# Experts' down product: weights stationary in a loop, output transposed back for the scatter

## Chip, cores and metric

One core of a Trainium2 chip runs one program: the whole network below in one launch, in float32. The metric is device time in microseconds. TensorE multiplies into PSUM (eight banks of 128 partitions x 512 floats), VectorE and ScalarE copy out of PSUM and do the elementwise work, SyncE (SP) issues the transfers of the weights. A matmul holds a stationary operand of up to 128 columns (a weight load) while the moving operand streams past.

## What is computed

Two blocks of two layers each over 256 tokens of width 1024. Nearly all of it is outside this change. The change is in the last part, a mixture of eight experts of which each token takes two:

```python
def moe_ffn(u, w_router, w13, w2):
    logits = (t @ w_router).astype(jnp.float32)
    top_val, top_idx = lax.top_k(logits, TOP_K)
    top_w = jax.nn.softmax(top_val, axis=-1)
    out = jnp.zeros_like(t)
    for e in range(N_EXPERTS):
        gate_e = jnp.sum(jnp.where(top_idx == e, top_w, 0.0), axis=-1)
        out = out + gate_e[:, None] * swiglu(t, w13[e], w2[e])
```

with `swiglu(x) = (silu(gate) * up) @ w2`, `gate, up = split(x @ w13)`. Model width D = 1024 (DT = 8 tiles of P = 128), hidden width 2816 (FT = 22 tiles), S = 256 tokens. Everything outside the experts (attention, convolution, mLSTM, S5, norms) stands in the same program before them; a layer norm and the store of the result come after.

## The kernel before

Activations lie transposed, features on the partitions: `h[:, k, :]` is tile k of 128 features for all tokens. The weights of the whole network go through `ring`, three slots per partition, filled by SP in the order of use: SP waits until a slot's last use is done (`chunk_done[slot]`), issues one transfer, and TensorE waits for it to land (`chunk_in[slot]`). Waits on semaphores are counted ahead by a `Plan`: each stage says how many chunks it uses and how often it fills and frees each PSUM bank (`full0` to `full7`, `free0` to `free7`), and a `Place` gives the count at any point of a loop. The class `Sides` is the entry of the experts' down product in that plan; the change replaces it.

The experts are a loop of eight on every engine. On TensorE each iteration loads the number of tokens that chose the expert and branches: at most 96 (`NARROW`), then `expert(e, 96)`, else `expert(e, 256)`. Both branches are stored one behind the other, the narrow one first; the loop's end stands behind the wide one. One expert, in TensorE's order:

- gather: two transposes of the gates (L1110), then eight products (L1117) that pick the expert's tokens out of `h_tok` by the one-hot matrix `sel`, into banks 4 to 7; ScalarE and VectorE copy them to `h` (L1470, L2368).
- up product (`up_rounds`, L1093): a loop of four rounds; a round is 11 groups of 8 products in three chunks (2, 2 and 1.5 MB), weights stationary, 96 token columns moving. With few tokens each 128x128 weight tile is used as two halves of 64 columns. ScalarE's silu (L1477) and VectorE's product (L2378) write `mid`, the hidden values, transposed.
- down product (L1136): tokens stationary (`mid[:, k, 0:96]`), 512 columns of `w2` moving, in two sides of 512 output columns, each side 22 products into one bank, in three chunks of 8, 7 and 7 tiles (2, 1.75 and 1.75 MB). The result lies with tokens on the partitions, as the scatter wants it. Per side VectorE copies bank to `y_pos` (L2384); ScalarE copies the second list of tokens (L1482), which only the wide branch fills.
- scatter (L1152): eight products of `y_pos` with `gate_sel` into banks 4 to 7, which VectorE scales and adds to `x` (L2389).

While it runs, VectorE prepares the next expert's `sel` (`pick`). SP's side is `stream_rounds` and `stream_sides` (L576, L585).

Of the kernel before, what the change touches and what calls it, by code (L numbers as in the profile page):

```python
# [133 lines left out]
class Sides:  # L134
# [4 lines left out]
    def __init__(self, edges, source):  # L139
        self.source, self.edges, self.parts = source, edges, len(edges) - 1  # L140

    def counts(self):
        return {"chunk": 2 * self.parts, "of " + self.source: 2, **{f"free{b}": 1 for b in range(LIN)}}
# [27 lines left out]
def stages():  # L171
# [57 lines left out]
        "upE": Rounds(4, (4, 4, 3), DT, "up_e"), "downE": Sides((0, 8, 15, 22), "down_e"),  # L229
        "scatter": uses(b4=2, b5=2, b6=2, b7=2),  # L230
# [134 lines left out]
def build(nc, dram, out, periods):  # L365
    plan = Plan()
    with ExitStack() as ctx:
# [101 lines left out]
        y_pos = flat(52, 8).rearrange("p (t n) -> p t n", t=TT)  # L469
        w_router = flat(60, 1)[:, 0:DT * NE].rearrange("p (k n) -> p k n", n=NE)  # L470
# [70 lines left out]

        def gathered(f):

            b = LIN + f % LIN
            return b, f // LIN + (1 if b == BANKS - 1 else 0)

        @block.sync
        def _(sp):
# [29 lines left out]
            def stream_sides(p):  # L578
                down = p.what
                for side in range(2):  # L580
                    src = dram[down.source][p.of("of " + down.source, side)]
                    for part, (lo, hi) in enumerate(zip(down.edges, down.edges[1:])):
                        slot, use = p.slot(side * down.parts + part)
                        sp.wait_ge(chunk_done[slot], use + 1)
                        sp.dma_start(ring[:, slot, 0:(hi - lo) * 512], src[:, lo * 512:hi * 512]).then_inc(chunk_in[slot], 16)  # L585

            for part, times in stages():
                names = [n for n in part if not isinstance(plan.stage[n], (dict, Made))]
                if not names:
                    continue  # L590
                if "upE" in names:
                    with sp.Fori(0, times) as e:
                        stream_rounds(place("upE", e))
                        stream_sides(place("downE", e))
# [15 lines left out]
        def _(pe):  # L610
# [57 lines left out]
            def mean(p):  # L668
# [10 lines left out]
                else:  # L679
                    for k in range(DT):  # L680
                        b = LIN + k % LIN
# [418 lines left out]
            def expert(e, width):  # L1100
# [24 lines left out]
                for b in range(LIN):  # L1125
                    if b not in [bank_of for _, bank_of, _, _ in late] or b < lists:
                        pe.wait_ge(bank_free[b], reads(p, b))
                for side in range(2):
                    for part, (first, last) in enumerate(zip(down.edges, down.edges[1:])):
                        slot = chunk_landed(p.slot(side * down.parts + part))  # L1130
                        if side == 0 and part == down.parts - 1:
                            for _, b, _, _ in late:
                                pe.wait_ge(bank_free[b], reads(p, b))
# [8 lines left out]
                y_side = lambda b: reads(p, b) + 1  # L1142
                p_out = place("scatter", e)
                pe.wait_ge(bank_free[7], reads(place("gather", e), 7, 0) + 1)
                for f in range(DT):
                    b, side = LIN + f % LIN, f // LIN
                    if f % LIN == 0:
                        for n in range(lists):
                            pe.wait_ge(bank_free[2 * side + n], y_side(2 * side + n))
# [27 lines left out]
        def _(act):  # L1177
# [287 lines left out]
            for e in steps.loop("expert", NE):  # L1465
# [12 lines left out]
                p = place("downE", e)  # L1478
                for side in range(2):
                    slot, use = p.slot((side + 1) * p.what.parts - 1)  # L1480
                    act.wait_ge(chunk_done[slot], use + 2)
                    act.activation(y_pos[:, 1, side * 512:(side + 1) * 512], bank(2 * side + 1),  # L1482
                                   ACT.Copy).then_inc(bank_free[2 * side + 1], 1)
# [9 lines left out]
        def _(dve):  # L1493
# [866 lines left out]
            def one_expert(e, between=None):  # L2360
# [19 lines left out]
                p = place("downE", e)  # L2380
                for side in range(2):
                    slot, use = p.slot((side + 1) * p.what.parts - 1)
                    dve.wait_ge(chunk_done[slot], use + 2)
                    dve.tensor_copy(y_pos[:, 0, side * 512:(side + 1) * 512], bank(2 * side)).then_inc(bank_free[2 * side], 1)  # L2384
                p = place("scatter", e)
                for f in range(DT):
                    b = LIN + f % LIN
# [151 lines left out]
def layout(a):  # L2539
# [39 lines left out]
        "down_e": cat([by_row(w) for w in a["moe_w2_2"][0]]),  # L2579
# [34 lines left out]
```

## Time and profile before

| | us |
|---|---|
| median of three runs | 3320.36 (3319.56 to 3325.61) |
| profiled execution, its own time | 3328.38 |
| its span, first to last instruction | 3326.6 |
| TensorE busy | 3142.5 (94% of the span) |
| VectorE, ScalarE busy | 1015.2, 490.2 |
| bytes moved by transfers | 732.27 MB, mean 220 GB/s |

A run's time is what the device needs for the program. The profile is one execution, with times in microseconds from its first instruction; its span and what lies around it make that execution's own time. The eight experts run from 2446.8 us to 3306 us. TensorE's matmuls are pipelined and their ends are modelled, so a mean length of a matmul overlaps its neighbours: the pace is the length of a stretch divided by its count. Code that TensorE runs is itself brought by a transfer queue, named "instruction" in the profile.

### The profile page before, as it was taken

The page shows a single profiled execution, that of the slowest core. Times are in us where ns is not written, and L with a number is a line of the kernel's source. Part 1 is how long each engine was busy: PE and PEld are TensorE (multiplying, and loading weights), DVE is VectorE, ACT ScalarE, POOL GpSimd, SP SyncE. Part 2 cuts the span into 40 slices and gives each one's busy share as a digit, 9 for nine tenths or more (in the row PEclk, how much of TensorE's full clock was granted, in tenths as well). Part 3 has the DMA queues.
Part 4 walks back from the last instruction along what each step waited for, and adds up shares of the span by engine and source line. Part 5 has one row for each costly group of instructions (what it writes and reads, how often), then busy time and mean ns, then how long its engine had stood idle before and what let it go on. Part 6 is the DMA issues. An engine that isn't in the chain of part 4 may idle for free.

```text
span 3326.6 us, 56334 instructions
## 1 busy us (share of the span) xinstructions
PE 3142.5 (94%) x24052; PEld 2632.1 (79%) x24053; DVE 1015.2 (31%) x2232; ACT 490.2 (15%) x1116; POOL 15.6 (0%) x27
## 2 busy tenths in 40 slices
PE   5999999999999999999999978997789999999998
PEld 4888888888888888888888757886676787668875
DVE  5213322330230222424016354377431121121112
ACT  1001022110100101211001301015330011101111
POOL 0000000000000000000000000000000000000000
PEclk8999999999999999999999989998899999999999
DMA  8645634464374473436436336750347988888885
GB/s 339 255 165 215 235 131 172 146 244 171 137 288 179 177 266 140 171 127 253 171 141 248 115 130 246 286 212 26 130 182 272 357 317 316 312 345 339 325 313 215
DMA packets 55480, 732.27 MB, mean 220 GB/s; under 512 B 6609, under 2 KB 6793, under 8 KB 10805
## 3 DMA queue, kind: packets, MB, share of 16 engines
q1 hardware_dynamic: 51364, 716.68, 56.4%
q0 software_dynamic: 3984, 13.74, 1.2%
q8 instruction: 94, 1.54, 0.2%
q14 instruction: 38, 0.30, 0.0%
HBM read 729.31 MB, written 4.23 MB: 221 GB/s over the span
## 4 chain that ended last, share of the span: by engine, by line
PE 82%; DMA 9%; DVE 5%; issue 2%; ACT 1%; SPq 0%; DVEq 0%; ACTq 0%
PE psum L653 50%; PE psum L1093 11%; PE psum L1136 9%; DMA ring<-in_up_dram 3%; PE psum L640 3%; PE psum L711 3%; DMA ring<-in_up_e_dram 2%; DVE ring L1511 2%; DMA ring<-in_down_e_dram 1%; PE psum L1117 1%; DVE work L1497 1%; PE psum L1152 1%; DMA ring<-in_w_gates_dram 1%; DMA ring<-in_w_qk_dram 1%; PE psum L693 1%
## 5 line engine op out<-in xcount | busy, mean ns | idle before, releaser
L653 PE MATMUL psum<-h_t,ring 128*128 128x256 f32 x5888 | 1289.4, 381 | 26.0 <-DMA ring<-in_up_dram 14.6
L653 PEld LDWEIGHTS psum<-h_t,ring 128*128 128x128 f32 x5888 | 1121.1, 191 | 192.8 <-issue 34.9
L653 PE MATMUL psum<-work,ring 128*128 128x256 f32 x2752 | 603.8, 382 | 16.8 <-DMA ring<-in_m_out_dram 7.6
L653 PEld LDWEIGHTS psum<-work,ring 128*128 128x128 f32 x2752 | 526.8, 192 | 92.0 <-DMA ring<-in_m_out_dram 8.2
L1093 PE MATMUL psum<-h_t,ring 128*64 128x96 f32 x11264 | 473.0, 246 | 6.9 <-DMA ring<-in_up_e_dram 6.8
L1093 PEld LDWEIGHTS psum<-h_t,ring 128*64 128x64 f32 x11264 | 468.3, 137 | 10.8 <-issue 8.6
L1136 PE MATMUL psum<-ring,work 128*96 128x512 f32 x704 | 304.3, 593 | 1.8 <-DMA ring<-in_down_e_dram 1.8
L1511 DVE SCALAR_TENSOR_TENSOR ring<-ring,cond 128x1024 f32<-128x1024 f32 x240 | 279.2, 1221 | 9.6 <-DMA ring<-in_ada_dram 8.5
L1136 PEld LDWEIGHTS psum<-ring,work 128*96 128x96 f32 x704 | 114.0, 163 | 186.4 <-issue 182.6
L1574 DVE TENSOR_TENSOR work<-work,psum 128x256 f32<-128x256 f32 (+1 forms) x118 | 49.7, 421 | 626.1 <-PE psum L653 611.2
L2378 DVE TENSOR_TENSOR work<-work,psum 128x256 f32 x176 | 74.1, 421 | 400.7 <-PE psum L1093 400.7
L1214 ACT ACTIVATE work<-psum 128x256 f32<-128x256 f32 x118 | 44.9, 382 | 741.3 <-PE psum L653 741.3
L1615 DVE SCALAR_TENSOR_TENSOR x_t<-psum,mod,x_t 128x256 f32<-128x256 f32 x56 | 27.1, 484 | 335.9 <-PE psum L653 335.9
L640 PE MATMUL psum<-work,ring 128*128 128x257 f32 x448 | 101.3, 384 | 26.5 <-DVE work L1625 26.4
L640 PEld LDWEIGHTS psum<-work,ring 128*128 128x128 f32 x448 | 85.8, 192 | 40.4 <-issue 27.6
L2384 DVE COPY work<-psum 128x512 f32<-128x512 f32 x16 | 11.1, 692 | 284.4 <-PE psum L1136 284.4
L1482 ACT ACTIVATE work<-psum 128x512 f32<-128x512 f32 x16 | 9.6, 597 | 539.9 <-PE psum L1136 539.9
L1477 ACT ACTIVATE work<-psum 128x256 f32 x176 | 65.8, 383 | 132.4 <-PE psum L1093 132.3
L711 PE MATMUL psum<-ring,h_t 128*128 128x256 f32 x384 | 83.4, 380 | 0.9 <-DMA ring<-in_w_v_dram 0.9
L1228 ACT ACTIVATE h_t<-x_t 128x256 f32<-128x256 f32 x56 | 22.6, 415 | 413.7 <-DVE x_t L1615 410.6
L711 PEld LDWEIGHTS psum<-ring,h_t 128*128 128x128 f32 x384 | 72.8, 190 | 11.5 <-issue 1.7
L1497 DVE TENSOR_TENSOR work<-work 128x1024 f32<-128x1024 f32 (+2 forms) x87 | 59.9, 729 | 3.3 <-issue 2.0
(339 smaller groups left out, 1558.4 us busy)
## 6 DMA issues: line engine op xcount, KB each, us to landing
ring<-in_up_e_dram SPq DMA_DIRECT2D x64, 2048.0 KB, 7.6
ring<-in_ada_dram SPq DMA_DIRECT2D x60, 2048.0 KB, 7.8
ring<-in_up_dram SPq DMA_DIRECT2D x55, 2048.0 KB, 8.1
ring<-in_down_e_dram SPq DMA_DIRECT2D x32, 1792.0 KB, 8.8
ring<-in_down_dram SPq DMA_DIRECT2D x20, 2816.0 KB, 9.6
ring<-in_up_e_dram SPq DMA_DIRECT2D x32, 1536.0 KB, 8.5
ring<-in_down_e_dram SPq DMA_DIRECT2D x16, 2048.0 KB, 8.9
ring<-in_w_qk_dram SPq DMA_DIRECT2D x12, 2048.0 KB, 8.7
```

The source lines that it names most:

```text
L640: mm = pe.matmul(psum[:, b * 512:b * 512 + S + 1], ring[:, slot, (m * DT + k) * P:(m * DT + k + 1) * P], raw[:, k, :], start=(k == 0), sto ...
L653: mm = pe.matmul(half(b), w, moving(k, j * lin.groups + m), start=(k == 0), stop=(k == depth - 1))
L693: mm = pe.matmul(half(6), ones[:, :], h[:, k, :], start=(k == 0), stop=(k == DT - 1))
L711: mm = pe.matmul(half(b), h[:, k, t * P:(t + 1) * P], ring[:, slot, k * 512 + n * S:k * 512 + (n + 1) * S], start=(k == 0), stop=(k == DT ...
L1093: mm = pe.matmul(half(b)[lo:hi, 0:width], w[:, lo:hi], h[:, k, 0:width], start=(k == 0), stop=(k == lin.depth - 1))
L1136: mm = pe.matmul(bank(2 * side + n)[0:slots(n), :], mid[:, k, n * P:n * P + slots(n)], ring[:, slot, (k - first) * 512:(k - first + 1) * 512],
L1214: act.activation(buf[:, m // 2, :], half(b), func).then_inc(bank_free[b], 1)
L1477: act.activation(mid[:, at(i, lin.groups, n), :], half(b), ACT.Silu).then_inc(bank_free[b], 1)
L1497: dve.tensor_tensor(o, a, b, op).then_inc(dve_done, steps.one())
L1511: e = dve.scalar_tensor_tensor(w, w, 1.0, cond[:, :], ALU.mult, ALU.mult, accum_out=col)
L1574: dve.tensor_tensor(o, buf[:, m // 2, :], half(b), ALU.mult).then_inc(bank_free[b], 1)
L2378: dve.tensor_tensor(o, o, half(b), ALU.mult).then_inc(bank_free[b], 1)
```

## The change

The experts' down product takes the form of the up product: `w2` is stationary, `mid` moves. The eight output blocks of 128 features are made in a loop of four rounds of two blocks; a block is 22 products, each in two halves of 64 columns in the narrow branch. A round's weights (44 tiles) come in three transfers of 15, 15 and 14 tiles, about 1 MB each, so an expert has 12 transfers of down weights where it had 6. The two blocks of a round go to banks 3 and 0. ScalarE copies each block (128 features x 256 columns) to `y_out`. The result now lies with features on the partitions, so a new stage `turn` transposes the eight blocks back on TensorE, four to a bank (banks 4 and 5, and 6 and 7 for a second list), after which VectorE copies to `y_pos` as before, and ScalarE copies the second list. The scatter goes to banks 0 to 3 instead of 4 to 7, and the last layer norm waits for those. The order of `w2` in memory follows (`by_tile` instead of `by_row`).

```diff
-class Sides:
+class Blocks:
+    def __init__(self, rounds, groups, depth, edges, source):
+        self.rounds, self.groups, self.depth, self.edges, self.source = rounds, groups, depth, edges, source
+        self.banks = [(LIN - 1 + m) % LIN for m in range(groups)]
...
-        "upE": Rounds(4, (4, 4, 3), DT, "up_e"), "downE": Sides((0, 8, 15, 22), "down_e"),
-        "scatter": uses(b4=2, b5=2, b6=2, b7=2),
+        "upE": Rounds(4, (4, 4, 3), DT, "up_e"), "downE": Blocks(4, 2, FT, (0, 15, 30, 2 * FT), "down_e"),
+        "turn": {"turned": 2, "free4": 1, "free5": 1, "free6": 1, "free7": 1},
+        "scatter": uses(b0=2, b1=2, b2=2, b3=2),
...
+        y_out = tiles(72, DT)
...
-            def stream_sides(p):
+            def stream_blocks(p):
                 down = p.what
-                for side in range(2):
+                with sp.Fori(0, down.rounds) as i:
+                    src = dram[down.source][p.of("of " + down.source, 0, i, 1)]
+                    for c, (lo, hi) in enumerate(zip(down.edges, down.edges[1:])):
+                        slot, use = p.slot(c, i)
                         sp.wait_ge(chunk_done[slot], use + 1)
-                        sp.dma_start(ring[:, slot, 0:(hi - lo) * 512], src[:, lo * 512:hi * 512]).then_inc(chunk_in[slot], 16)
+                        sp.dma_start(ring[:, slot, 0:(hi - lo) * P], src[:, lo * P:hi * P]).then_inc(chunk_in[slot], 16)
...
-                        b = LIN + k % LIN
+                        b = k % LIN
                         pe.wait_ge(bank_free[b], reads(p, b) - 1 + k // LIN)
...
-                for side in range(2):
-                    for part, (first, last) in enumerate(zip(down.edges, down.edges[1:])):
-                        slot = chunk_landed(p.slot(side * down.parts + part))
-                        for n in reversed(range(lists)):
-                            for k in range(first, last):
-                                mm = pe.matmul(bank(2 * side + n)[0:slots(n), :],
-                                               mid[:, k, n * P:n * P + slots(n)],
-                                               ring[:, slot, (k - first) * 512:(k - first + 1) * 512],
-                                               start=(k == 0), stop=(k == FT - 1))
-                        mm.then_inc(chunk_done[slot], 1)
+                columns = ((0, P // 2), (P // 2, P)) if width <= NARROW else ((0, P),)
+                with pe.Fori(0, down.rounds) as i:
+                    for n in range(down.groups * FT):
+                        m, k = n // FT, n % FT
+                        b = down.banks[m]
+                        if k == 0:
+                            pe.wait_ge(bank_free[b], reads(p, b, 0, i, 1))
+                        if n == FT - len(late):
+                            for _, late_b, _, _ in late:
+                                pe.wait_ge(bank_free[late_b], reads(p, late_b))
+                        if n in down.edges:
+                            first = n
+                            slot = chunk_landed(p.slot(down.edges.index(n), i))
+                        w = ring[:, slot, (n - first) * P:(n - first + 1) * P]
+                        for lo, hi in columns:
+                            mm = pe.matmul(half(b)[lo:hi, 0:width], w[:, lo:hi], mid[:, k, 0:width],
+                                           start=(k == 0), stop=(k == FT - 1))
+                        if n + 1 in down.edges:
+                            mm.then_inc(chunk_done[slot], 1)
+                        elif k == FT - 1:
+                            mm.then_inc(bank_full[b], 1)
+
+                p_turn = place("turn", e)
+                for f in range(DT):
+                    b, side = down.banks[f % 2], f // LIN
+                    pe.wait_ge(bank_free[b], reads(p, b, f // 2) + 1)
+                    for n in range(lists):
+                        into = LIN + side + 2 * n
+                        if f % LIN == 0:
+                            pe.wait_ge(bank_free[into], reads(p_turn, into))
+                        mm = pe.transpose(bank(into)[0:slots(n), f % LIN * P:(f % LIN + 1) * P],
+                                          y_out[:, f, n * P:n * P + slots(n)], ident[:, :])
+                    if f % LIN == LIN - 1:
+                        mm.then_inc(signal["turned"], 1)
...
-                    b, side = LIN + f % LIN, f // LIN
+                    b, side = f % LIN, f // LIN
...
+                for f in range(DT):
+                    b = p.what.banks[f % 2]
+                    act.wait_ge(*block_end(p, f % 2, f // 2))
+                    act.activation(y_out[:, f, :], half(b), ACT.Copy).then_inc(bank_free[b], 1)
+                p = place("turn", e)
                 for side in range(2):
-                    act.wait_ge(chunk_done[slot], use + 2)
-                    act.activation(y_pos[:, 1, side * 512:(side + 1) * 512], bank(2 * side + 1),
+                    act.wait_ge(signal["turned"], p.of("turned", side + 1))
+                    act.activation(y_pos[:, 1, side * 512:(side + 1) * 512], bank(LIN + 2 + side),
...
-                    dve.tensor_copy(y_pos[:, 0, side * 512:(side + 1) * 512], bank(2 * side)).then_inc(bank_free[2 * side], 1)
+                    dve.wait_ge(signal["turned"], p.of("turned", side + 1))
+                    dve.tensor_copy(y_pos[:, 0, side * 512:(side + 1) * 512], bank(LIN + side)).then_inc(bank_free[LIN + side], 1)
...
-        "down_e": cat([by_row(w) for w in a["moe_w2_2"][0]]),
+        "down_e": cat([by_tile(w, 2) for w in a["moe_w2_2"][0]]),
```

## Rows read from the trace of the kernel before

**Rows 1.** The page: busy times of the engines, and the queue of instructions.

```profile
PE 3142.5 (94%) x24052; PEld 2632.1 (79%) x24053; DVE 1015.2 (31%) x2232; ACT 490.2 (15%) x1116; POOL 15.6 (0%) x27
...
q8 instruction: 94, 1.54, 0.2%
```

**Rows 2.** Stretches: PE, PEld, DVE, ACT, POOL busy (instructions), PEclk, DMA share, GB/s.

```profile
2446.80:2560.80 114.00, 106.09 (x1546) 81.19 (x1546) 22.99 (x58) 14.79 (x31) 0.00 (x0) 0.96 0.79 305
...
2778.70:2884.20 105.50, 104.08 (x1546) 79.42 (x1546) 17.71 (x43) 14.80 (x31) 0.00 (x0) 1.00 0.85 328
...
2556.40:2566.60 10.20, 5.71 (x27) 5.72 (x28) 1.54 (x3) 1.15 (x3) 0.00 (x0) 0.50 0.02 4
```

**Rows 3.** TensorE in order of time: start, length, line, count [idle before].

```profile
2438.26 1.53 PE L1048 MATMUL psum<-ident,h_t 128*128 128x128 f32 x12
...
2560.89 0.68 PE L1110 MATMUL psum<-ident,work 128*128 128x128 f32 x2 [6.57 <-issue]
...
2567.52 44.26 PE L1093 MATMUL psum<-h_t,ring 128*64 128x96 f32 x1056
...
2782.67 44.03 PE L1093 MATMUL psum<-h_t,ring 128*64 128x96 f32 x1056
...
2842.17 38.01 PE L1136 MATMUL psum<-ring,work 128*96 128x512 f32 x88
2880.01 3.62 PE L1152 MATMUL psum<-work 96*128 96x256 f32 x16
2884.28 0.43 PE L1110 MATMUL psum<-ident,work 128*128 128x128 f32 x2 [0.64 <-DVE x_t L2389]
...
2888.18 35.05 PE L1093 MATMUL psum<-h_t,ring 128*64 128x96 f32 x832
...
2993.93 59.01 PE L1093 MATMUL psum<-h_t,ring 128*64 128x96 f32 x1408
```

**Rows 4.** Two stretches within up products, columns as in rows 2.

```profile
2798.00:2812.00 14.00, 14.00 (x344) 13.95 (x340) 0.00 (x0) 5.01 (x11) 0.00 (x0) 1.00 0.99 391
...
2888.10:2948.00 59.90, 59.47 (x1411) 58.76 (x1409) 9.27 (x22) 10.92 (x25) 0.00 (x0) 1.00 0.87 338
```

**Rows 5.** Groups of instructions, whole kernel: busy, mean ns | idle before, releaser.

```profile
L1093 PE MATMUL psum<-h_t,ring 128*64 128x96 f32 x11264 | 473.0, 246 | 6.9 <-DMA ring<-in_up_e_dram 6.8
...
L2384 DVE COPY work<-psum 128x512 f32<-128x512 f32 x16 | 11.1, 692 | 284.4 <-PE psum L1136 284.4
L1477 ACT ACTIVATE work<-psum 128x256 f32 x176 | 65.8, 383 | 132.4 <-PE psum L1093 132.3
```

**Rows 6.** All engines in order of time at the end of expert 3's down product.

```profile
2880.22 0.69 DVE L2384 COPY work<-psum 128x512 f32<-128x512 f32 x1 [18.19 <-PE psum L1136]
2880.35 0.33 SPq L576 DMA_DIRECT2D ring<-in_up_e_dram  x1
```

**Rows 7.** Transfers by line: count, KB each, median us from issue to landing.

```profile
ring<-in_up_e_dram SPq DMA_DIRECT2D x64, 2048.0 KB, 7.6
...
ring<-in_m_v_dram SPq DMA_DIRECT2D x2, 1024.0 KB, 4.8
```

**Rows 8.** A stretch of straight code, columns as in rows 2.

```profile
620.00:885.00 265.00, 263.59 (x1218) 230.81 (x1218) 60.33 (x140) 21.21 (x48) 0.00 (x0) 1.00 0.49 186
```

**Rows 9.** Transfer queues of the same stretch: packets, MB, share.

```profile
q8 instruction: 10, 0.16, 0.2%
```

**Rows 10.** Transfer queues from 2380 to 2562 us.

```profile
q8 instruction: 8, 0.13, 0.3%
```

**Rows 11.** Transfer queues from 2562 us to the end, all of them.

```profile
q1 hardware_dynamic: 18256, 237.51, 80.7%
q14 instruction: 1, 0.01, 0.0%
```

**Rows 12.** Transfer queues from 887 to 1750 us, second pass of the layer loop.

```profile
q8 instruction: 33, 0.54, 0.3%
```

**Rows 13.** Transfer queues from 2554.3 to 2561 us.

```profile
q8 instruction: 2, 0.03, 1.8%
```

More of the change, by code:

```diff
@@ L131, in counts @@
         return c
-class Sides:
-    def __init__(self, edges, source):
-        self.source, self.edges, self.parts = source, edges, len(edges) - 1
+class Blocks:
+    def __init__(self, rounds, groups, depth, edges, source):
+        self.rounds, self.groups, self.depth, self.edges, self.source = rounds, groups, depth, edges, source
+        self.banks = [(LIN - 1 + m) % LIN for m in range(groups)]
     def counts(self):
-        return {"chunk": 2 * self.parts, "of " + self.source: 2, **{f"free{b}": 1 for b in range(LIN)}}
+        c = {"chunk": self.rounds * SLOTS, "of " + self.source: self.rounds}
+        for b in self.banks:
+            c[f"free{b}"] = self.rounds
+        for b in self.banks[:-1]:
+            c[f"full{b}"] = self.rounds
+        return c
 class Made:
@@ L540, in round_end, with block_end @@
             return bank_full[b], products(p, b, k + after * p.what.per_full[b], i, p.what.per_full[b])
+        def block_end(p, m, i):
+            if m == p.what.groups - 1:
+                slot, use = p.slot(SLOTS - 1, i)
+                return chunk_done[slot], use + 2
+            b = p.what.banks[m]
+            return bank_full[b], products(p, b, 0, i, 1)
         def gathered(f):
@@ L593, in _ @@
                         stream_rounds(place("upE", e))
-                        stream_sides(place("downE", e))
+                        stream_blocks(place("downE", e))
                 elif times > 1:
@@ L1478, in _ @@
                 p = place("downE", e)
+                for f in range(DT):
[3 more added lines that the diff above has]
+                p = place("turn", e)
                 for side in range(2):
[L1480 to L1483 removed]
+                    act.wait_ge(signal["turned"], p.of("turned", side + 1))
+                    act.activation(y_pos[:, 1, side * 512:(side + 1) * 512], bank(LIN + 2 + side),
+                                   ACT.Copy).then_inc(bank_free[LIN + 2 + side], 1)
             layer_norm(place("ln3"))
@@ L2379, in one_expert @@
                 pick(at(e, 1, 1))
-                p = place("downE", e)
+                p = place("turn", e)
                 for side in range(2):
-                    slot, use = p.slot((side + 1) * p.what.parts - 1)
-                    dve.wait_ge(chunk_done[slot], use + 2)
-                    dve.tensor_copy(y_pos[:, 0, side * 512:(side + 1) * 512], bank(2 * side)).then_inc(bank_free[2 * side], 1)
+                    dve.wait_ge(signal["turned"], p.of("turned", side + 1))
+                    dve.tensor_copy(y_pos[:, 0, side * 512:(side + 1) * 512], bank(LIN + side)).then_inc(bank_free[LIN + side], 1)
                 p = place("scatter", e)
                 for f in range(DT):
-                    b = LIN + f % LIN
+                    b = f % LIN
                     dve.wait_ge(bank_full[b], products(p, b, f // LIN))
```

13 lines of the change are left out of this document (2 added, 11 removed).

## The prediction, made blind

> **What bounds the kernel now.** I read the page's busy times first: TensorE is busy 94% of the span [rows 1], so a change counts through TensorE's own time or through its waits. Then the stretches of the experts [rows 2]: the first takes 114.0 us, an undisturbed one 105.5 us with TensorE busy for 104.1; the reader is to see how little is idle. The order of TensorE's work [rows 3] fills those 105.5 us: gather 3.9, up product 59.5 (2782.67 to 2842.17), down product 38.0, scatter 3.6, and 0.6 ahead of the next gather, waiting for VectorE's last sum. Third, the ring. An expert's weights are 33 MiB, 34.6 MB; its stretch shows 328 GB/s [rows 2], the best one 391 GB/s at a DMA share of 0.99 [rows 4]. The up product consumes 22 MiB, 23.1 MB, in 59.0 us when it waits for nothing [rows 3]: 391 GB/s as well. It lives on a lead; the slower down product (11.5 MB in 38.0 us, 303 GB/s) is where the ring catches up. Fourth, one row stands out: after expert 0 TensorE sat idle 6.57 us ahead of L1110 on "issue", that is on nothing the profile shows; after expert 3 the same place cost 0.64 us [rows 3].
>
> **The products.** Removed: 88 matmul records of 128x512 per expert, 38.0 us [rows 3]. Added: 4 rounds x 2 blocks x 22 depths x 2 halves = 352 products of L1093's form (128x64 weights, 96 columns), which are two records each there (11264 for 8 x 704 products [rows 5]): 704 records. One costs 59.01 / 1408 = 41.9 ns [rows 3]. Operands, halves and widths are those of L1093, so I take this: 29.5 us. Gain 8.5 us per expert, 68.1 in eight.
>
> **The tail.** Before, the scatter starts as the last down matmul ends [rows 3]: side 0 was copied long ago, and side 1's copy, 0.2 us after the end [rows 6], runs beside the scatter. After, the last block has to be copied by ScalarE (383 ns for 128x256 [rows 5]), transposed, and copied again. Blocks 0 to 6 are copied during the loop: a block lasts 3.7 us, and ScalarE is busy for 14.8 us of an expert's 105.5 [rows 2], so they cost 0. A transpose is one record; 12 took 1.53 us, 0.13 each [rows 3]. Side 0: four transposes 0.5, a hand-over of 0.2, VectorE's copy 0.69 [rows 5], a hand-over of 0.2: the scatter starts 1.6 us after the last product. Side 1's copy follows 0.7 us behind, within the 1.8 us of the scatter's first half, and costs 0; without that cover 0.7. Behind this wait of TensorE are queued the scatter, VectorE's sums and the next gather, so the 1.6 counts in full. Bounds: 0.9 (one copy and one hand-over) to 3.0 (both sides' copies in a row). In eight: +12.8. The scatter now uses banks 0 to 3 and no longer holds the gather's; that may return up to 0.3 of the 0.64 us, which I leave at 0.
>
> **The ring.** Down weights come in 12 pieces of about 1 MB instead of 6 of up to 2 MB. SP's twelve issues of 0.33 us [rows 6] are 4 us in 30, and nothing else is on its queue. A slot's round: its products 2.5 us (60 records), 0.3 until SP issues (the last product ends at 2880.02, the issue is at 2880.35 [rows 3, 6]), and 4.8 until 1 MB has landed [rows 7]: 7.6, against the 7.5 that three slots' products take, so 0.1 per round, 0.4 per expert. Overlap stretches the landing: 2 MB take 7.6 us [rows 7], 2.2 over what 391 GB/s needs. Lower bound 0; upper, if the 338 GB/s of an up product's stretch [rows 4] were all there is: 34.6 MB take 102.4 us against the 97.8 of TensorE's new chain (105.5 − 0.8 − 8.5 + 1.6), +4.6. I take 1.0 per expert, nearer to the slot's own sum: +8.0. The Trainium skill, DMA: Bandwidth & Descriptors, Measured, gives 341 GB/s for a transfer of 1 MB; by it the down weights would need 33.8 us instead of 29.5, 34 us in all. This case's row of 4.8 us stands beside it.
>
> So far −68.1 + 12.8 + 8.0 = −47.3 us.
>
> **The code.** TensorE's instructions are fetched by a queue of their own: 94 packets, 1.54 MB [rows 1], 16 KB each. In a stretch of straight code 10 packets came for 1218 matmuls and 1218 weight loads [rows 8, 9]; with the waits between them a piece is 256 instructions of 64 bytes. The expert loop is fetched once: eight pieces between 2380 and 2562 us, then none to the end [rows 10, 11], though the loop ran seven more times. So TensorE holds at least eight pieces. It doesn't hold the layer loop, a program of some 30 pieces: its second pass fetched 33 [rows 12]. The limit lies between, and no row puts it closer.
>
> How many pieces does the loop need? Per expert 1546 matmuls [rows 2], 1408 of them four passes over a body of 352: 490 stored, as many weight loads, and by the code some 50 waits and register steps: 1,030 instructions, 4.0 pieces. From anywhere but a boundary that touches five; a sixth is fetched ahead; the loop's end, behind the wide branch that never runs (all of L1093 has 96 columns [rows 5]), brings one and its successor: eight, as counted. After: 88 stored down pairs become 176, and 8 transposes and some 25 waits come in: 1,250 instructions, 4.9 pieces. Six are touched, unless the loop's head lies in the first tenth of a piece, a seventh is fetched ahead, two at the end: nine.
>
> If only eight are held and the oldest goes first, then of nine in a circle each is gone just before it is wanted. Straight code hides that, being fetched a piece ahead: the up products' idle time, the fetched first one's too, is all for weights, 6.8 of 6.9 us [rows 5]. Two jumps per expert don't: over the wide branch, and back to the head. Expert 0 prices the first: 6.57 − 0.60 = 6.0 us idle, with two pieces fetched in it [rows 13]; around it the granted clock was 0.50, the lower level, 1.2 GHz, for 10.2 us [rows 2], and from L1110 to the up product it took 6.6 us (2560.89 to 2567.52) where expert 4 took 3.9 (2884.28 to 2888.18) [rows 3], 2.7 more. The kernel before pays these 8.7 us once; the changed one would pay them seven times, six more: 36.0 + 16.2. The jump back has no row; in the layer loop it lies under queued matmuls. Between 0 and 6.0 us I take 4.0, because the 6.0 were for two pieces and here one is missing, with nothing queued that covers it: 7 x 4.0 = 28.0. Sum +80.2.
>
> Is eight the limit? I count on no room that no row has shown, so the forecast takes eight. The Trainium skill, Runtime: NRT & Kernel Launch, Instruction fetch mechanics, gives TensorE a FIFO of 128 KiB, 2,048 instructions, refilled in blocks of 16 KiB: eight. The trace agrees with the block and with at least eight; the window of two blocks of which that section also speaks it contradicts, since an up body of 2.8 pieces reran without a fetch [rows 11]. By the rule of eight the time is the forecast's; with more room it is the first rival's.
>
> **Forecast.** −47.3 + 80.2 = +32.9. The profiled execution took 3328.4 (span 3326.6 and 1.8 around it), 8.0 over the runs' median of 3320.4; on its own time the sum gives 3361.3, on the median 3353.
>
> **Rivals.**
> 1. Nine pieces are held: the code costs nothing new, 3320.4 − 47.3 = 3273. For it: at least eight are held, and no row shows a ninth to fail. Against: nothing shows one to spare. It decides by whether the ninth piece fits.
> 2. Nine are held, but the 1 MB pieces starve TensorE, 4.6 per expert instead of 1.0: 3273 + 29 = 3302. For it: the up product already waits now and then (6.8 us in all [rows 5]). Against: one piece's 4.8 us nearly fits the slots.
> 3. The new form brings nothing because its halves don't overlap. L1093 is that form at its price, so it has no chance of its own.
>
> **How the numbers follow.** Forecast 0.56, rival 1 0.34, rival 2 0.10. The forecast's own range is 3325 to 3379: 3273 plus 52.2 (jump back free) up to 3273 plus 94.2 (6.0 for it) and 12 of ring or tail. What a measurement of this kernel can tell from no change is about 0.2%, 6.6 us. Slower 0.52, all from the forecast, of which 0.02 each may fall within and below if fetches are shorter beside an idle ring; rival 2 gives 0.08 faster and 0.02 within. Faster 0.34 + 0.08 + 0.02 = 0.44, within 0.04. The range runs from rival 1 with a tail of 0.9 or a ring that costs nothing (3264) to 3378, and leaves out some 0.15.
>
> **What would show it.** Down product: 704 records per expert near 41.9 ns; scatter 1.6 us after the last product; about 1 us per expert waited for down weights. The instruction queue: packets through all eight experts, nine in each, some 160 instead of 94, "issue" of about 10 us ahead of each L1110, and half the clock behind it. If that queue is silent after expert 0, the step on the code was wrong and the time is rival 1's.

## The result, and the profile after

The changed kernel is slower: 3384.6 us median of 4 runs (3377.5 to 3398.2) against 3323.0 for the kernel before on the same chip (3319.6 to 3327.0, 4 runs), a ratio of 1.018, 95% interval [1.017, 1.020]. Forecast were +33 us; it came to +62, above the range's end of 3378. The profiled execution took 3398.2 us, its span 3396.3, 69.7 more than before.

The page: busy times and the queue of instructions (before: [rows 1]).

```profile
PE 3114.4 (92%) x29044; PEld 2780.9 (82%) x29045; DVE 1016.3 (30%) x2232; ACT 514.3 (15%) x1180; POOL 15.6 (0%) x27
...
q8 instruction: 158, 2.59, 0.3%
```

TensorE is busy for 28 us less, and the span is 70 us longer, so nearly 100 us of idle time are new. The instruction queue carried 158 packets where it carried 94. Stretches of two experts (columns as in [rows 2]), then 17 us around the first hand-over:

```profile
2562.10:2676.27 114.17, 100.43 (x2170) 97.60 (x2171) 17.85 (x42) 17.77 (x39) 0.00 (x0) 0.95 0.80 304
2676.27:2794.77 118.50, 101.19 (x2170) 98.45 (x2171) 17.86 (x42) 17.78 (x39) 0.00 (x0) 0.95 0.77 293
...
2551.02:2568.05 17.03, 5.95 (x34) 5.86 (x34) 2.49 (x6) 1.49 (x4) 0.00 (x0) 0.60 0.28 114
```

An expert that took 105.5 us takes 114 to 120 with the hand-over to the next, and the granted clock falls in each, as it did only in the first one before: 0.60 over these 17 us, 0.95 over each of the two experts. TensorE in order of time from expert 0's last down product to the up product of the next, then expert 2's down product (answers to [rows 3]):

```profile
2543.34 2.53 PE L1156 MATMUL psum<-work,ring 128*64 128x96 f32 x56 [0.33 <-DMA ring<-in_down_e_dram]
2545.80 1.08 PE L1171 MATMUL psum<-ident,work 128*96 128x128 f32 x8
2547.30 3.72 PE L1186 MATMUL psum<-work 96*128 96x256 f32 x16 [0.41 <-DVE work L2421]
2562.10 0.69 PE L1126 MATMUL psum<-ident,work 128*128 128x128 f32 x2 [11.08 <-issue]
2562.58 5.54 PE L1133 MATMUL psum<-work 128*128 128x96 f32 x32
2568.05 29.64 PE L1109 MATMUL psum<-h_t,ring 128*64 128x96 f32 x704
...
2743.64 5.12 PE L1156 MATMUL psum<-work,ring 128*64 128x96 f32 x120
2749.04 5.07 PE L1156 MATMUL psum<-work,ring 128*64 128x96 f32 x116 [0.28 <-DMA ring<-in_down_e_dram]
2755.30 7.48 PE L1156 MATMUL psum<-work,ring 128*64 128x96 f32 x176 [1.19 <-DMA ring<-in_down_e_dram]
2763.06 2.70 PE L1156 MATMUL psum<-work,ring 128*64 128x96 f32 x60 [0.28 <-DMA ring<-in_down_e_dram]
2766.80 7.48 PE L1156 MATMUL psum<-work,ring 128*64 128x96 f32 x176 [1.05 <-DMA ring<-in_down_e_dram]
2776.45 2.53 PE L1156 MATMUL psum<-work,ring 128*64 128x96 f32 x56 [2.16 <-DMA ring<-in_down_e_dram]
2778.91 1.08 PE L1171 MATMUL psum<-ident,work 128*96 128x128 f32 x8
```

The tail is as forecast: transposes behind the last product, the scatter 1.4 to 1.5 us after it. Behind the scatter lie 11 us of "issue" and a gather at the lower clock (5.3 to 6.6 us for its products instead of 3.7). And the down product is broken up by waits for its weights: 35.3 us in this expert, of which 5.0 are waits. Waits of TensorE from 2440 us to the end (total, times, longest), then the down product's group (busy, mean ns | idle before), and its transfers (count, KB, us to landing; [rows 7] before) with the instruction queue from 2562 us on, which was silent before [rows 11]:

```profile
PE psum L1126 <- issue: 76.5, 7, 11.7
PE psum L1156 <- DMA ring<-in_down_e_dram: 24.7, 28, 2.5
PE psum L1109 <- DMA ring<-in_up_e_dram: 10.5, 12, 1.5
...
PE psum L699 <- issue: 2.5, 1, 2.5
```

```profile
L1156 PE MATMUL psum<-work,ring 128*64 128x96 f32 x5632 | 247.9, 249 | 25.6 <-DMA ring<-in_down_e_dram 24.7
```

```profile
q8 instruction: 61, 1.00, 0.5%
...
ring<-in_down_e_dram SPq DMA_DIRECT2D x56, 960.0 KB, 5.1
...
ring<-in_down_e_dram SPq DMA_DIRECT2D x28, 896.0 KB, 5.5
```

**Where the 69.7 us come from.** I read each expert's phases from the timeline of both kernels: gather, up, down, transposes, scatter, hand-over. Both profiled executions took longer than their kernel's other runs; by the medians the change came to 61.6, so some 8 us of what follows belong to these two executions. Sums over the eight experts, before and after:

| phase | before | after | difference | forecast |
|---|---|---|---|---|
| down product, first to last | 303.0 | 273.0 | −30.0 | −68.1 + 8.0 |
| turn and scatter | 28.9 | 41.3 | +12.4 | +12.8 |
| idle at seven hand-overs | 10.2 | 76.5 | +66.3 | +64.0 (36.0 + 28.0) |
| gather (clock) | 35.8 | 50.6 | +14.8 | +16.2 |
| up product | 481.4 | 483.3 | +1.9 | in the ring's 8.0 |
| behind the last expert | 20.5 | 24.9 | +4.4 | 0 |

The products alone are 5632 records of 41.9 ns, 236.0 us; so the down phase holds 37 us of waiting for weights. Only 24.7 show as idle time; the group's busy time has swollen as well, to 247.9 us against 235.9 in a kernel with hardly a gap (e7), since a record's 0.25 us from issue to end also cover a part of each gap. The ring cost 37.0 + 1.9 = 39 us, not 8; that is 31 of the 37 us by which the span misses the forecast, and the epilogue, which also comes behind a jump (2.5 us of "issue" at L699), is 4 more.

### The profile page after: what moved, and what is told of

It reads as the page before. It is cut to its first block, busy times and chain, and to the rows that moved or that the text cites. A ratio compares the mean times of both kernels' runs of the same rounds, so it can differ in the third digit from the quotient of the medians.

```text
span 3396.3 us, 67094 instructions
## 1 busy us (share of the span) xinstructions
PE 3114.4 (92%) x29044; PEld 2780.9 (82%) x29045; DVE 1016.3 (30%) x2232; ACT 514.3 (15%) x1180; POOL 15.6 (0%) x27
## 4 chain that ended last, share of the span: by engine, by line
PE 78%; DMA 12%; DVE 5%; issue 4%; ACT 1%; SPq 0%; DVEq 0%; ACTq 0%
PE psum L669 50%; PE psum L1109 11%; PE psum L1156 4%; DMA ring<-in_down_e_dram 4%; DMA ring<-in_up_e_dram 3%; PE psum L656 3%; PE psum L727 2%; DMA ring<-in_up_dram 2%; DVE ring L1549 2%; PE psum L1133 1%; PE psum L1186 1%; DMA ring<-in_w_qk_dram 1%; DVE work L1535 1%; PE psum L709 1%; DMA ring<-in_m_out_dram 1%
## 5 line engine op out<-in xcount | busy, mean ns | idle before, releaser
L1109 PE MATMUL psum<-h_t,ring 128*64 128x96 f32 x11264 | 474.8, 246 | 10.6 <-DMA ring<-in_up_e_dram 10.5
L1109 PEld LDWEIGHTS psum<-h_t,ring 128*64 128x64 f32 x11264 | 469.3, 137 | 15.3 <-issue 12.8
L1156 PE MATMUL psum<-work,ring 128*64 128x96 f32 x5632 | 247.9, 249 | 25.6 <-DMA ring<-in_down_e_dram 24.7
L1156 PEld LDWEIGHTS psum<-work,ring 128*64 128x64 f32 x5632 | 238.4, 138 | 34.1 <-DMA ring<-in_down_e_dram 33.6
L1248 ACT ACTIVATE work<-psum 128x256 f32<-128x256 f32 x118 | 45.0, 383 | 738.5 <-PE psum L669 738.5
L1516 ACT ACTIVATE work<-psum 128x256 f32<-128x256 f32 x64 | 24.6, 384 | 494.4 <-PE psum L1156 494.4
L2421 DVE COPY work<-psum 128x512 f32<-128x512 f32 x16 | 10.3, 686 | 260.2 <-PE psum L1171 260.2
L1126 PE MATMUL psum<-ident,work 128*128 128x128 f32 x16 | 5.5, 446 | 78.4 <-issue 76.5
```

What stands on the lines that cost most here:

```text
L1109: mm = pe.matmul(half(b)[lo:hi, 0:width], w[:, lo:hi], h[:, k, 0:width], start=(k == 0), stop=(k == lin.depth - 1))
L1156: mm = pe.matmul(half(b)[lo:hi, 0:width], w[:, lo:hi], mid[:, k, 0:width], start=(k == 0), stop=(k == FT - 1))
L1248: act.activation(buf[:, m // 2, :], half(b), func).then_inc(bank_free[b], 1)
```

## The experiments

Theory: TensorE holds eight pieces of 256 instructions, the changed expert loop needs nine, and each jump to a missing piece costs idle time and then half clock; beside it the ring starves on pieces of 1 MB. "Piece" stands for two things in what follows: 16 KB of TensorE's code, or the weights that one transfer brings. Positions below are counts of the program in pieces of code: the changed loop's head lies at 56.48, its narrow branch ends at 61.33, the tail behind the wide branch is at 64.32.

**Move the loop, change nothing in it.**

```diff
+            for _ in range(38):     # e1; 50 in e2
+                pe.matmul(psum[0:NE, 5 * 512:5 * 512 + NE], ident[:, 0:NE], ident[:, 0:NE], start=True, stop=True)
```

> The changed kernel with 38 tiny products (8x8 of the identity, 152 instructions) on TensorE ahead of the expert loop, in a place where it waits for VectorE; nothing in the loop is changed. By the code the loop's head then lies at 0.08 of a 16 KB piece instead of 0.49, the narrow branch ends at 0.92 of its fifth piece, so it touches five pieces instead of six and needs eight in all instead of nine. Theory (eight pieces are held): no instruction packets after the first expert, the 11 us of idle ahead of L1126 and the half clock go in six of seven hand-overs: 3385 - 66 - 15 + 0 to 10 of new waits on the ring = 3304 to 3316. Rival (the two jumps cost this by themselves, or the amount of code does): 3385 to 3390, packets as before.

> As the run before with 50 tiny products instead of 38: the head lies at 0.27 of a piece, the narrow branch ends at 0.11 of its sixth, nine pieces. Theory: as the changed kernel, 3380 to 3398, packets through all experts. Rival (the added products themselves, or any other place of the loop, make it faster): as the run before.

The control took 3388.3 us (3375 to 3405; ratio 1.018 [1.015, 1.021]), as the changed kernel. The fit spread: 12 runs from 3302 to 3384, median 3355. Its best run is the theory's; in its profiled execution, one of 3376, the first hand-over cost 6.4 us and the six others 10.7 to 12.3: there it didn't fit. So 38 products help, sometimes; why not always was open.

**Give the kernel before a ninth piece.** Its own down product, its own weights, and 40 products of 8x8 within the narrow branch (end at 61.14 instead of 60.52):

```diff
+                if width <= NARROW:
+                    for _ in range(40):
+                        pe.matmul(half(last)[0:NE, 0:NE], ident[:, 0:NE], ident[:, 0:NE], start=True, stop=True)
```

> The kernel before with 40 tiny products (8x8, 160 instructions) in the narrow branch ahead of the gather's transposes; the product, its pieces and its tail are those of before. The narrow branch then ends at 0.14 of a sixth piece, so nine pieces are needed. Theory: the added work, 80 records of 25 to 45 ns in eight experts, 16 to 29 us, and the code, 7 x 10.4 + 6 x 2.7 us less one jump already paid, about 83: 3323 + 100 to 112 = 3420 to 3435. Rival (the code costs only together with the new product): 3339 to 3352.

3433.6 us, ratio 1.032 [1.030, 1.033]. Waits of TensorE in the expert part, then its instruction queue from 2562 us on:

```profile
PE psum L1110 <- issue: 80.1, 14, 11.3
```

```profile
q8 instruction: 63, 1.03, 0.5%
```

The idle time and the packets of the changed kernel appear without the change. The code's length alone brings them.

**Small pieces in the kernel before.**

```diff
-"downE": Sides((0, 8, 15, 22), "down_e"),
+"downE": Sides((0, 4, 8, 12, 15, 19, 22), "down_e"),
```

> The kernel before with its down weights in 12 pieces of 0.75 to 1 MB instead of 6. Theory (small pieces hurt only a product that consumes at the ring's best rate): a piece of four tiles is used for 3.5 us, three slots 10.4, against 3.5 + 0.3 + 5 until the next has landed: hidden, 3320 to 3328. Rival (1 MB pieces cost some 3 us per expert by themselves): 3345.

3325.8 us, ratio 0.9996 [0.9987, 1.0006]: pieces of 0.75 to 1 MB cost nothing there, and among its longest waits none is for down weights. The price of small pieces belongs to the faster product.

**A fit with room.** 34 products ahead of the loop and 14 in the wide branch:

```diff
+            for _ in range(34):
+                pe.matmul(psum[0:NE, 5 * 512:5 * 512 + NE], ident[:, 0:NE], ident[:, 0:NE], start=True, stop=True)
...
+                if width > NARROW:
+                    for _ in range(14):
+                        pe.matmul(half(last)[0:NE, 0:NE], ident[:, 0:NE], ident[:, 0:NE], start=True, stop=True)
```

> The changed kernel with 34 products of 8x8 (136 instructions) ahead of the expert loop and 14 more in the wide branch that never runs, so that by a count of the program the loop's head lies at 57.01 pieces of 256 instructions, the end of the narrow branch at 61.86 and the loop's tail at 65.07: eight pieces touched or fetched ahead (57 to 62, 65, 66), as in the earlier fit, but neither jump within the last 20 instructions of a piece (there they lay at 61.92 and 64.91). Theory (eight pieces are held, nine are not, and a jump close to a piece's end lets one more be fetched): 3303 to 3325 us in every run, hand-overs 2 to 7 without idle time on issue, q8 silent after the second expert. Rival A (it isn't the count of pieces that matters but that the loop reaches over more than some distance): 3375 to 3400 as the control. Rival B (what is held varies from run to run): a spread of 50 us and more, as in the earlier fit.

3295.8 us (3289.9 to 3306.7), ratio 0.991 [0.988, 0.993]: 89 us under the changed kernel, with the same products, pieces and branches, and faster than the kernel before. Waits of TensorE in the expert part, then three hand-overs in order of time:

```profile
PE psum L1161 <- DMA ring<-in_down_e_dram: 21.5, 26, 2.3
PE psum L1131 <- issue: 9.9, 7, 6.6
```

```profile
2554.59 0.68 PE L1131 MATMUL psum<-ident,work 128*128 128x128 f32 x2 [6.61 <-issue]
2555.06 6.01 PE L1138 MATMUL psum<-work 128*128 128x96 f32 x32
...
2659.93 0.43 PE L1131 MATMUL psum<-ident,work 128*128 128x128 f32 x2 [0.54 <-issue]
2660.20 3.71 PE L1138 MATMUL psum<-work 128*128 128x96 f32 x32
...
2763.04 0.43 PE L1131 MATMUL psum<-ident,work 128*128 128x128 f32 x2 [0.58 <-issue]
```

One hand-over pays, six don't, and the gather behind them runs at full clock, as in the kernel before; from 2562 us on the instruction queue brought nothing. The code's term is settled: 66.3 + 14.8 us and the epilogue's 4.4 are gone.

**Which end was too near.** Two halves between e1 and e5: the narrow branch's end at 61.92 with the tail moved away, and the tail at 64.91 with the branch's end at 61.86.

```diff
-            for _ in range(34):
+            for _ in range(38):      # e10
...
-                    for _ in range(14):
+                    for _ in range(4):      # e11
```

> Between the two fits: the narrow branch ends at 61.92 pieces as in the one that spread from 3302 to 3384, the loop's tail lies at 65.13, clear of a piece's end, as in the one that took 3295.8. If the narrow branch's end, 20 instructions ahead of a piece's end, let one more be fetched: 3300 to 3385, spread. If it was the tail's: 3290 to 3307.

> The other half: the narrow branch ends at 61.86 as in the fit that took 3295.8, the loop's tail lies at 64.91, 22 instructions ahead of a piece's end, as in the one that spread. If the tail's jump so near the end of a piece let one more be fetched: 3300 to 3385, spread. If it was the narrow branch's end: 3290 to 3307.

e10: 3354.2 us (3334 to 3381, 6 runs). e11: 3302.6 (3280 to 3306; ratio 0.992 [0.991, 0.994]). So it isn't the tail. What e1 and e10 share is the four products more ahead of the loop, by which the branch's end lies 20 instructions ahead of a piece's end instead of 36. That a jump so near the end sometimes lets one more piece be fetched fits this; it isn't shown by itself, since the loop's head moves along with the branch's end (57.08 instead of 57.01). Within one execution of e10 both outcomes occur, the cheap one once; three hand-overs in order of time:

```profile
2673.31 0.68 PE L1131 MATMUL psum<-ident,work 128*128 128x128 f32 x2 [12.03 <-issue]
...
2776.28 0.43 PE L1131 MATMUL psum<-ident,work 128*128 128x128 f32 x2 [0.59 <-issue]
...
2889.98 0.47 PE L1131 MATMUL psum<-ident,work 128*128 128x128 f32 x1 [11.80 <-issue]
```

The instruction queue brought five packets in the 14 us around the first of them, five around the third, and none in the 12 us around the second.

**Without the wide branch**, which these inputs never enter; in e7 also larger pieces, in e8 the rounds written out:

```diff
-                with pe.If(many <= NARROW):
-                    expert(e, NARROW)
-                with pe.Else():
-                    expert(e, S)
+                expert(e, NARROW)
...
-"downE": Blocks(4, 2, FT, (0, 15, 30, 2 * FT), "down_e"),
+"downE": Blocks(2, 4, FT, (0, 30, 59, 4 * FT), "down_e"),      # e7
...
-                with pe.Fori(0, down.rounds) as i:
+                for i in range(down.rounds):                      # e8
```

> The changed kernel without the wide branch, into which these inputs never go: no forward jump is left, and the loop is 4.85 pieces in a row, seven touched or fetched ahead. Theory (the idle time on issue, 76.5 us with the first, and the half clock behind it, 15 us, are the code's alone): 3384.6 - 70 - 15 = 3300, 3293 to 3313, down product at 30 to 33 us per expert. Rival A (the idle time gave the ring its lead; without it TensorE waits for weights instead, up to 4.6 us per expert more): 3320 to 3340. Rival B (the hand-over costs its 10 us whatever the code): 3375 to 3395.

> As the kernel without the wide branch, but the down product in two rounds of four output blocks, its weights in three pieces of 30, 29 and 29 tiles (1.9 MB) per round, six per expert as before the change: 6.2 pieces of code in a row, eight touched or fetched ahead. The products, their form and the bytes are the same. Theory (the 25 us that TensorE waited for down weights are owed to the pace of the stream, 391 GB/s in the best stretches, which any size of piece meets): within 6 us of the run without the wide branch. Rival (1 MB pieces don't fill the three slots' time): 12 to 24 us faster than it, with under 1 us per expert waited for down weights.

> As the kernel without the wide branch, but the four rounds of the down product written out: 9.0 pieces of code in a row (56.5 to 65.5), eleven touched or fetched ahead, and the jump back the only jump beside the up product's loop. Theory (straight code is fetched ahead for nothing, and a jump to a missing piece costs 4 to 5 us idle and about 1 us of clock): 7 x 5 to 6, so 35 to 45 us slower than the run without the wide branch. Rival A (the refetch of straight code takes time too, or takes DMA time from the weights): 60 us and more slower. Rival B (one missing target is covered by the products still queued): within 10 us of it.

e6: 3304.9 us, ratio 0.993 [0.990, 0.995], 0.2 us idle at every hand-over. e7: 3261.5, ratio 0.980 [0.978, 0.983]; 43 us under e6, far outside the theory's 6: the pace isn't what binds. e8: 3355.1, ratio 1.008 [1.005, 1.010]. e8's waits of TensorE in the expert part:

```profile
PE psum L1126 <- issue: 43.5, 7, 7.2
PE psum L1156 <- DMA ring<-in_down_e_dram: 29.7, 36, 2.6
```

Its one jump per expert costs 6.2 us at each hand-over where e6 has 0.2, and its gathers 46.7 us where e6's take 33.1: 42.1 + 13.6, or 8.0 us per jump back, not the 5 to 6 expected. The medians stand 50 us apart, outside the 35 to 45 expected, and they would stand further apart had e6 not begun its experts 20 us later than e8 (below). Its down product, straight code that is fetched anew each time, took 275.0 us, e6's 270.9: the 4 us are less than the 10.6 by which this phase differs between two executions of e6's program (below), so straight code hides its fetches as far as these traces can tell. Waits and transfers of e7, expert part:

```profile
PE psum L1109 <- DMA ring<-in_up_e_dram: 9.2, 12, 1.4
PE psum L1156 <- DMA ring<-in_down_e_dram: 5.3, 8, 1.2
```

```profile
ring<-in_down_e_dram SPq DMA_DIRECT2D x32, 1856.0 KB, 9.2
...
ring<-in_down_e_dram SPq DMA_DIRECT2D x16, 1920.0 KB, 9.1
```

```profile
L1156 PE MATMUL psum<-work,ring 128*64 128x96 f32 x5632 | 235.9, 246 | 5.5 <-DMA ring<-in_down_e_dram 5.3 <-issue 0.2
```

The same products and bytes now take 238.8 us in the down phases, 2.8 over the records' 236.0.

**Size, rounds or rows?** e7 differs from e6 in three ways: bigger pieces, two rounds instead of four, longer rows in a packet. e9 keeps two rounds and halves the pieces; e12 keeps the pieces, but for one tile that moves from the third to the second, and halves the rows.

```diff
-"downE": Blocks(2, 4, FT, (0, 30, 59, 4 * FT), "down_e"),
+"downE": Blocks(2, 4, FT, (0, 15, 30, 45, 60, 74, 4 * FT), "down_e"),      # e9
...
-  sp.dma_start(ring[:, slot, 0:(hi - lo) * P], src[:, lo * P:hi * P])...
+  sp.dma_start(ring[:, slot, :].rearrange("p (h c) -> p h c", h=2)[:, :, 0:(hi - lo) // 2 * P],
+               src[:, lo * P:hi * P].rearrange("p (h c) -> p h c", h=2))...      # e12
```

> The kernel with two rounds of four output blocks, 3261.5 us with three pieces per round, with six pieces per round (15, 15, 15, 15, 14, 14 tiles, about 1 MB, two turns of the three slots): products, code but for a few waits, bytes and their order are the same, only each piece is half as big. Theory (a piece's round of issue and landing is too long for three slots of 2.5 us, so that the size of the pieces costs the 43 us): 3295 to 3312, with 22 to 30 us waited for down weights. Rival A (the two rounds instead of four, or where the code lies, give the 43 us): 3256 to 3268. Rival B (both have a part): 3275 to 3290.

> The kernel with two rounds of four output blocks and three pieces per round (3261.5 us), but each piece is laid into its slot in two halves, so that a row of a partition lands in two packets of 7.5 or 7 KB, as in the 1 MB pieces, in place of one of 15 KB; pieces, issues, bytes, code and products are the same. In the runs so far a packet of 7680 bytes takes 0.34 us of one DMA engine (16 engines: 361 GB/s), one of 15360 bytes 0.62 us (397 GB/s), where the products want 391. Theory P (the shorter rows' pace is what the smaller pieces cost): 3280 to 3290, as with six pieces per round. Theory L (it is the turn of a slot, issue and landing of 5.1 us in which two other slots' products are done in 4.9): 3258 to 3268. Both: in between, near 3272.

e9: 3284.6 us, ratio 0.986 [0.984, 0.989]. e12: 3264.1, ratio 0.982 [0.979, 0.984], as e7 (down phases 240.3 us). So short rows cost nothing here and the theory of the rows falls; small pieces cost some 20 us, less than the 43 that e9's theory put on them, with 12 us waited for down weights instead of 22 to 30. That left 20 us between e6 and e9, which ran on different chips; e6, e9 and e7 again, on one:

> The kernel without the wide branch, four rounds of two output blocks with three pieces of 1 MB each, now on one chip with the next. If the difference of 20 us between the two was the chip's: within 6 us of the next one. If the rounds have a part: 12 to 25 us slower than the next.

> The kernel without the wide branch, two rounds of four output blocks with six pieces of 1 MB each, on one chip with the one before. If the chip made the difference: within 6 us of it, both 3284 to 3306. If the rounds have a part: 12 to 25 us faster.

> Two rounds with three pieces of 2 MB on the same chip, as the floor of the ring's cost: 3258 to 3268, 22 to 43 us under the two others. Of what those two cost more than this one, the part that both share is the pieces' size.

e13: 3299.1 us, ratio 0.993 [0.991, 0.995]. e14: 3278.6, 0.986 [0.984, 0.989]. e15: 3265.5, 0.981 [0.979, 0.982]. By the totals the rounds seem to have a part of 20 us. The timelines say otherwise. The first gather of e13, then of e14:

```profile
2461.68 0.69 PE L1126 MATMUL psum<-ident,work 128*128 128x128 f32 x2 [1.84 <-DVE work L2387]
```

```profile
2446.16 0.69 PE L1126 MATMUL psum<-ident,work 128*128 128x128 f32 x2 [1.85 <-DVE work L2387]
```

The two profiled executions lie 26.6 us apart. Of these, 15.5 are lost before the experts begin, in code that is the same in both; 6.5 lie in the up products, also the same, and 4.2 in the down products. Ahead of the experts the weights landed later; waits and transfers up to 2430 us in e13, then in e14:

```profile
PE psum L669 <- DMA ring<-in_up_dram: 20.9, 18, 4.4
```

```profile
ring<-in_up_dram SPq DMA_DIRECT2D x55, 2048.0 KB, 8.8
```

```profile
PE psum L669 <- DMA ring<-in_up_dram: 12.3, 11, 3.9
```

```profile
ring<-in_up_dram SPq DMA_DIRECT2D x55, 2048.0 KB, 8.1
```

e6 shows the same late start on another chip (2463.9, landings of 9.0), so it seems to go with that program; what in it slows those transfers stays open. Some 19 us of e6's distance from e7, whose experts began at 2445.2, are this late start too. The down phases alone: e13 260.3, e14 256.1, e15 238.7. The size of the pieces costs 17 to 22 us in these, 32 in e6 against e7 and 34 in the changed kernel against e7. The 4 us between e13 and e14 are less than the 10.6 between e6 and e13, which are one program: these runs show no part of the rounds.

## Why the prediction was right and wrong

**The products: right.** 704 records per expert at 41.9 ns; 235.9 us busy in all where the ring keeps up.

**The tail: right.** 1.5 us per expert against 1.6.

**The code: right in the mechanism and the sum, with some luck in its terms.** Eight pieces are held and nine are not: e3 shows it with the kernel before's own product, e5 with the changed one's. The queue carried 158 packets where some 160 were forecast; idle time and clock came to 81.1 us where 80.2 were. But the price of the jump back was a guess, and off: alone it costs 6.0 us idle (e8), where 4.0 were taken. The jump over the wide branch alone cost 6.0 too, in expert 0 of the kernel before. Both together cost 10.3 (76.5 / 7, less the 0.6 of a hand-over that fits) and not 12.0, so they don't simply add up, and that 6.0 + 4.0 comes out so near is luck. The Trainium skill, Runtime: NRT & Kernel Launch, Instruction fetch mechanics, gives TensorE a FIFO of 2,048 instructions in blocks of 256: eight, as e3 and e5 show. Its further sentence, that a taken jump out of a window of two pages forces a fetch, the measurement decides against here: in e5 six hand-overs, each with a jump over the wide branch and one back to the loop's head eight pieces before, passed with 0.5 to 0.6 us idle.

**The ring: the step that failed.** I took 1.0 us per expert "nearer to the slot's own sum"; the changed kernel paid 39 us in the profiled execution, 4.9 per expert, above even the upper bound of 4.6. The term that was mis-sized is the landing. The slot's sum used that of a lone 1 MB transfer, 4.8 us [rows 7], which left 0.1 us per turn of three slots. In the stream the medians are 5.1 and 5.5 us, and they vary: in the last expert, the first two lines below (3326 to 3367 us), they are 6.8 and 7.1. There the same sum gives 2.5 us of products, 0.3 until the issue and 7.0 until the landing, 9.8 against the 7.4 of three slots' products, so 2.4 per turn. TensorE waits 2.3 to 2.5 us there, at every third piece (176 records are three pieces):

```profile
ring<-in_down_e_dram SPq DMA_DIRECT2D x6, 960.0 KB, 6.8
ring<-in_down_e_dram SPq DMA_DIRECT2D x4, 896.0 KB, 7.1
```

```profile
3335.13 7.51 PE L1156 MATMUL psum<-work,ring 128*64 128x96 f32 x176 [2.34 <-DMA ring<-in_down_e_dram]
3345.11 7.48 PE L1156 MATMUL psum<-work,ring 128*64 128x96 f32 x176 [2.46 <-DMA ring<-in_down_e_dram]
3354.93 11.41 PE L1156 MATMUL psum<-work,ring 128*64 128x96 f32 x232 [2.34 <-DMA ring<-in_down_e_dram]
```

So the way of counting, once per turn of three slots, was right, and the landing that went into it wrong. With the medians the sum gives 0.5 to 0.9 us per turn, 16 to 28 us in the 32 turns; the rest of the 37 would lie in turns like those of the last expert. Why 1 MB takes 4.8 us to land in one stretch and 7 in another is not shown. The price varies with it: with the same products and pieces of 1 MB the down phases of the kept traces run from 256 (e14) to 283 us (e2), and the changed kernel's 273 is one of these. With 2 MB a landing of 9.2 us and 0.3 until the issue stand against 9.8 of the other two slots' products, and it holds: 5.3 us waited in all (e7). With the slower product of the kernel before 1 MB holds too (e4). The pace of the stream, from which I drew the upper bound, isn't the limit: e7 and e12 move the same bytes in less time. The range failed with this step: its upper end, 3378, allowed 12 us for "ring or tail" on top of the code, though the text's own bound for the ring was 37, 29 more than the 8 in its sum. With these 29 it would have ended near 3396 (3273 + 94.2 + 29) and held the 3385.

**The rivals.** Rival 1 is what remains when the code fits: e5, 3295.8 us, 23 over its 3273 (15 over, counted from the 3327.8 of the kernel before on e5's chip). The ring is what it lacks: e5's down phases take 266 us, 30 over the records'. Rival 2 had the ring's cause, pieces of 1 MB, and nearly its price, 4.6 per expert, but the price by luck, since it came from the pace of the stream; its other condition, nine pieces held, was wrong. The measured time is the forecast's code with rival 2's ring. I treated the two as cases that exclude each other. Rival 3 is out: the halves run at L1093's price.

**A version that beats both.** e5 keeps the wide branch and everything the change does, and takes 0.991 of the kernel before. Without the wide branch and with 2 MB pieces it is 0.980 (e7), for inputs whose experts all have at most 96 tokens. Both together weren't tried: that body is longer than the one that just fits.

## What to carry to other kernels

A loop's body costs not only its instructions but the pieces it touches, with those behind its jumps; count them, and where the count is one over, fewer than 200 instructions that compute nothing of use can be worth more than the change itself (89 us here). A slot of a ring must be refilled while the other slots are consumed: compare issue plus landing *under load*, piece by piece, with the time of the others' products, and expect a faster consumer to expose pieces that were large enough before. And where two unknown costs can both occur, the range has to hold their sum.

## What the runs showed that I had not expected

- With the branch's end 20 instructions ahead of a piece's end, e1 and e10 spread over 82 and 47 us, and within one execution of e10 one hand-over cost 0.6 us and others 12. With it at 36 instructions (e5, e11) no hand-over of the profiled executions behind the first did, and the runs spread over 17 and 26 us.
- Packets of 7.5 KB in place of 15 KB cost nothing in the stream (e12 against e7, 3264 and 3261 us).
- The same code ahead of the expert loop ran later in one program (e6, e13) on two chips: its experts began at 2463.9 and 2461.7 us, those of the other programs at 2435 to 2448, with 2 MB landing in 8.8 to 9.0 us where the others have 7.8 to 8.4. Nothing here tells why.
